# First unit of a hybrid decoder step: order of loads, set-up products and state-space tables

## What was changed

B is loaded ahead of x. VectorE's set-up (setup_q) and the first product of B come ahead of its two squares of x, two more products ahead of the scaling, the last behind it. TensorE makes taps and input tables after the fourth of its eight u products; the first input piece comes ahead of gate 0, and input piece 3 and output pieces 0 and 1 ahead of gate 4. The Toeplitz tiles stand at gates 0 to 3 instead of 1 to 4. ScalarE copies the input tables ahead of u_pool, makes the scan's factor tables at gates 1 and 4 instead of 3 and 5, and copies output pieces 0 and 1 (and issues their transfers) before gate 4. No computation is added or removed.

```diff
--- before.py
+++ after.py
@@ -122,21 +122,25 @@
         for c in range(8):
             if c == 2 and ffn >= 0:
                 yield ("norm", "n2", ffn)
+            if c == 4 and v == 0:
+                yield from tables(0, "taps0", "bin0", "bin1", "taps1", "bin2", "bin3")
             if c % 2 == 0:
                 yield ("w", "u", v, c // 2)
             yield ("p", "u", v, c)
 
     yield ("norm", "n1", 0)
     yield from mixer_head(0, -1)
-    yield from tables(0, "taps0", "bin0", "bin1", "taps1", "bin2", "bin3")
     for m in range(AHEAD):
-        if 1 <= m < 5:
-            yield from tables(0, "toep%d" % (m - 1))
+        if m < 4:
+            yield from tables(0, "toep%d" % m)
+        if m == 4:
+            yield ("p", "y", 0, 0)
+            yield ("p", "y", 0, 1)
         yield ("w", "gate", 0, m)
         yield ("p", "gp", 0, m)
         yield ("p", "gs", 0, m)
-    for i in range(4):
-        yield ("p", "y", 0, i)
+    yield ("p", "y", 0, 2)
+    yield ("p", "y", 0, 3)
     for m in range(AHEAD):
         yield ("p", "yp", 0, m)
     yield from mixer_tail(0)
@@ -459,9 +463,9 @@
     def sp_program(e):
         e.dma_start(out=sA[:], in_=ssmA_d[:, 0]).then_inc(s_inA, 16)
         e.dma_start(out=kk[:], in_=kvec_d).then_inc(s_kc, 16)
+        e.dma_start(out=sB[:], in_=ssmB_d[:, 0]).then_inc(s_inB, 16)
         for m in (0, 1, 2, 6):
             e.dma_start(out=X[0][:, m, 0:TBP], in_=x_tT[m * 128:(m + 1) * 128, 0:TBP]).then_inc(s_x[0][m], 16)
-        e.dma_start(out=sB[:], in_=ssmB_d[:, 0]).then_inc(s_inB, 16)
         e.dma_start(out=vecs[:], in_=vecs_d).then_inc(s_vec, 16)
         e.dma_start(out=sC[:], in_=ssmC_d[:, 0]).then_inc(s_inC, 16)
         e.dma_start(out=ddiag[:], in_=ddiag_d[:, 0]).then_inc(s_inD, 16)
@@ -686,6 +690,13 @@
             for c in range(first, 8):
                 if c == 2:
                     stats("n2", ffn)
+                if c == 4 and v == 0:
+                    tap_tile(0, 0)
+                    bin_tile(0, 0)
+                    bin_tile(0, 1)
+                    tap_tile(0, 1)
+                    bin_tile(0, 2)
+                    bin_tile(0, 3)
                 wt = weights("u", v, c // 2, 256)
                 pt = main("u", v, c)
                 for k in range(KT):
@@ -817,22 +828,18 @@
         e.wait_ge(s_init, 4)
         stats("n1", 0)
         head(0, -1)
-        tap_tile(0, 0)
-        bin_tile(0, 0)
-        bin_tile(0, 1)
-        tap_tile(0, 1)
-        bin_tile(0, 2)
-        bin_tile(0, 3)
+        bin_piece(0, 0)
         for m in range(AHEAD):
-            if 1 <= m < 5:
-                toep_tile(0, m - 1)
+            if m < 4:
+                toep_tile(0, m)
+            if m == 4:
+                bin_piece(0, 3)
+                out_piece(0, 0)
+                out_piece(0, 1)
             gates(0, m, "gp")
             gates(0, m, "gs")
-            if m in (0, 2, 3):
-                bin_piece(0, (0, 0, 1, 2)[m])
-        out_piece(0, 0)
-        out_piece(0, 1)
-        bin_piece(0, 3)
+            if m < 2:
+                bin_piece(0, m + 1)
         out_piece(0, 2)
         out_piece(0, 3)
         for m in range(AHEAD):
@@ -1099,27 +1106,32 @@
         turn_cosines(0)
         for t in range(4):
             u_ssm(0, t)
+        for i in range(4):
+            bin_out(0, i)
         for g in range(4):
             u_pool(0, g)
-        for i in range(4):
-            bin_out(0, i)
+
+        def y_half(h):
+            for i in range(2 * h, 2 * h + 2):
+                y_out(0, i)
+                if i == 0:
+                    for t in range(4):
+                        e.wait_ge(s_u8[t], 128)
+                e.wait_ge(s_y8, i + 1)
+                for g in range(4, 8):
+                    e.dma_start(out=gyT[16 * g:16 * g + 16, i, :, 0:CH], in_=U8[:, 8 * i + g, 0:CH]).then_inc(s_gyl[i], 16)
+
         for m in range(AHEAD):
-            if 1 <= m < 5:
-                toep_out(0, m - 1)
-            if m == 3:
+            if m < 4:
+                toep_out(0, m)
+            if m == 1:
                 factors(0, 0)
-            elif m == 5:
+            if m == 4:
                 factors(0, 1)
+                y_half(0)
             gate_out(0, m, 0)
             gate_out(0, m, 1)
-        for i in range(4):
-            y_out(0, i)
-            if i == 0:
-                for t in range(4):
-                    e.wait_ge(s_u8[t], 128)
-            e.wait_ge(s_y8, i + 1)
-            for g in range(4, 8):
-                e.dma_start(out=gyT[16 * g:16 * g + 16, i, :, 0:CH], in_=U8[:, 8 * i + g, 0:CH]).then_inc(s_gyl[i], 16)
+        y_half(1)
         tail(0)
         for u in range(NU):
             v = u + 1
@@ -1669,17 +1681,18 @@
 
         setup_phases(0)
         turn_phases(0)
+        setup_q(0)
+        setup_product(0, 0, 0, "B")
         square("n1", 0, 6)
         square("n1", 0, 7)
-        setup_q(0)
+        setup_product(0, 0, 1, "B")
+        setup_product(0, 1, 0, "B")
         e.wait_ge(s_vec, 16)
         e.tensor_scalar(out=psc2[:], in0=vecs[:, V_PSC:V_PSC + 16], scalar1=2.0, scalar2=None, op0=ALU.mult).then_inc(s_dc, 1)
         tick()
         for m in range(KT):
             scale("n1", 0, m)
-        for h in range(2):
-            for part in range(2):
-                setup_product(0, h, part, "B")
+        setup_product(0, 1, 1, "B")
         taps_out(0, 0)
         taps_out(0, 1)
         for h in range(2):
```

## The program it belongs to

```python
h = rmsnorm(x, norm1_g[l])
proj = h @ w_in[l]                      # u_pool | u_ssm | gate_pool | gate_ssm
dt = exp(log_dt);  ab = exp(lam * dt);  q = (ab - 1) / lam      # complex, per state
bb = q * B                              # the B side of the S5 recurrence
h_t = ab * h_{t-1} + bb @ u_t           # 32 groups of 16 channels, 64 states each
y_s = Re(C @ h_t) + D * u
y_ssm = glu_out(gelu(y_s))
y_pool = pool_mixer(u_pool)             # windows 2, 4, 8, 16
x = x + (sigmoid(gate_pool) * y_pool + sigmoid(gate_ssm) * y_ssm) @ w_out[l]
x = x + conv_ffn(rmsnorm(x, norm2_g[l]))
```

## The kernel as it stood

| what | value |
|---|---|
| time before, median of 3 (range) | 1749.79 us (1749.01 to 1750.22) |
| the profiled execution: its own time, its span | 1749.58 us, 1747.9 us |
| spans of the 8 cores | 1742.4 to 1747.9 us |
| busy share of TensorE, VectorE, ScalarE, GpSimd | 94%, 63%, 33%, 10% |
| TensorE products of pooled output 3 to 5 of unit 0 start | 123.06 us |
| VectorE's wait for TensorE before the fourth input piece (at 93.06 us) | 1.57 us |
| first TensorE work of the feed-forward part of unit 0 | 204.25 us |

### Profiler output for the unedited kernel

The page is one execution under the profiler, slowest core; times in us unless marked ns, Lnnn a source line. Parts: engine busy times, 40 slices in busy tenths (PEclk is TensorE's granted clock), DMA queues, the critical chain, the costliest instruction groups (busy, mean ns, idle before and its releaser), DMA issues.

```text
span 1747.9 us, 31358 instructions; the slowest of 8 cores (1742.4 to 1747.9 us)
## 1 busy us (share of the span) xinstructions
PE 1640.2 (94%) x11609; PEld 1060.0 (61%) x11616; DVE 1102.4 (63%) x1567; ACT 576.0 (33%) x758; POOL 183.0 (10%) x350
## 2 busy tenths in 40 slices
PE   4949999999999999999999999999899999989996
PEld 2625666666666665566666666666566666655664
DVE  6876688344688588568744568734558855556633
ACT  4713333114333225543302433312333321323321
POOL 1001011110011110001011001111001111001110
PEclk9969999999999999999999999999999999999998
DMA  8818666996666797475699476676857678745663
GB/s 173 143 17 161 111 106 105 170 196 105 111 118 106 135 196 161 73 119 103 102 184 205 79 120 106 109 136 104 206 95 125 107 121 145 156 73 98 109 114 101
DMA packets 123251, 218.75 MB, mean 125 GB/s; under 512 B 64288, under 2 KB 64928, under 8 KB 123040
## 3 DMA queue, kind: packets, MB, share of 16 engines
q0 software_dynamic: 49824, 167.79, 57.5%
q1 hardware_dynamic: 70256, 47.15, 10.5%
q10 hardware_dynamic: 3024, 1.81, 0.4%
HBM read 357.36 MB, written 19.41 MB: 216 GB/s over the span
## 4 chain that ended last, share of the span: by engine, by line
PE 78%; DVE 11%; DMA 5%; issue 3%; ACT 3%; DVEq 0%; SPq 0%; ACTq 0%; POOL 0%; POOLq 0%
PE pm L880 16%; PE pm L904 15%; PE pm L885 15%; PE pm L746 10%; PE pm L762 5%; PE pm L693 5%; PE pm L809 3%; PE pside L667 2%; PE pm L682 2%; PE pm L797 2%; DVE cb L1188 1%; DVE T L1185 1%; ACT Toep L959 1%; DVE h L1188 1%; DVE sc L1185 1%
## 5 line engine op out<-in xcount | busy, mean ns | idle before, releaser
L880 PE MATMUL pm<-h,wr 128*128 128x346 bf16 (+1 forms) x2080 | 332.1, 311 | 5.1 <-DVE a_ff L1185 5.1
L885 PE MATMUL pm<-h,wr 128*128 128x344 bf16 (+1 forms) x2080 | 328.7, 310 | 0.0
L1188 DVE SCALAR_TENSOR_TENSOR cb<-pm,vecs,cb 128x688 f32<-128x688 f32 (+1 forms) x264 | 247.7, 938 | 103.5 <-ACT cb L1145 64.0
L904 PE MATMUL pm<-a_ff,wr 128*128 128x344 bf16 (+1 forms) x2112 | 311.7, 310 | 0.5 <-DMA wr<-down_tiles 0.5
L904 PEld LDWEIGHTS pm<-a_ff,wr 128*128 128x128 bf16 x2112 | 206.2, 98 | 104.3 <-issue 0.8
L880 PEld LDWEIGHTS pm<-h,wr 128*128 128x128 bf16 x2080 | 198.3, 97 | 115.4 <-issue 10.2
L885 PEld LDWEIGHTS pm<-h,wr 128*128 128x128 bf16 x2080 | 201.9, 97 | 106.5
L746 PE MATMUL pm<-h,wr 128*128 128x344 bf16 (+1 forms) x1536 | 243.1, 312 | 6.0 <-ACT tz L1070 2.5
L1161 ACT ACTIVATE cb<-cb 128x688 f32<-128x688 f32 (+1 forms) x132 | 103.2, 782 | 309.4 <-DVE cb L1188 309.3
L746 PEld LDWEIGHTS pm<-h,wr 128*128 128x128 bf16 x1536 | 150.2, 98 | 86.8 <-issue 9.4
L1145 ACT ACTIVATE cb<-pm,vecs 128x688 f32<-128x688 f32 (+1 forms) x132 | 122.3, 927 | 109.1 <-PE pm L880 93.3
(11 more groups left out here) (179 smaller groups left out, 1438.9 us busy)
## 6 DMA issues: line engine op xcount, KB each, us to landing
wr<-up_tiles POOLq DMA_DIRECT2D x132, 512.0 KB, 5.3
wr<-down_tiles POOLq DMA_DIRECT2D x66, 512.0 KB, 7.1
wr<-gate_tiles POOLq DMA_DIRECT2D x48, 512.0 KB, 7.5
wr<-u_tiles POOLq DMA_DIRECT2D x24, 512.0 KB, 5.2
wG<-glu_tiles POOLq DMA_DIRECT2D x48, 256.0 KB, 10.9
wr<-out_tiles POOLq DMA_DIRECT2D x24, 512.0 KB, 5.8
scrx<-X SPq DMA_DIRECT2D x16, 344.0 KB, 13.4
X<-scrx SPq DMA_DIRECT2D x16, 344.0 KB, 21.2
```

The costliest lines, as they stand in the source:

```text
L880: ins = e.matmul(p_g[:, hi, 0:n + 2], lhsT=wt[:, k, 0:128], rhs=h2[:, k, hi * n:hi * n + n + 2], start=k == 0, stop=k == KT - 1)
L885: ins = e.matmul(p_v[:, hi, 0:n], lhsT=wt[:, k, 128:256], rhs=h2[:, k, 2 + hi * n:2 + hi * n + n], start=k == 0, stop=k == KT - 1)
L904: ins = e.matmul(pt[:, hi, 0:n], lhsT=wt[:, f % 16, :], rhs=a_ff[:, k, hi * n:hi * n + n], start=k == 0, stop=k == FT - 1)
L1188: return e.scalar_tensor_tensor(out=out, in0=a, scalar=s, in1=c, op0=op0, op1=op1)
```

## Forecast, written ahead of the run

VectorE was taken to pace the first unit up to the gate merge: 6.3 us gained at the C products, 5.7 at the scan, 7.0 with the fourth input piece; likeliest gain 7.5, so 1742.3 us, range 1738.5 to 1747.0.

## Timing with the edit

Run time stayed within half a per cent, down by 0.37%.

The changed kernel takes 1743.65 us, against 1750.12 us before (medians of six runs each): ratio 0.9963, 95% interval 0.9950 to 0.9976, 6.5 us faster. The profiled execution took 1742.7 us.

The account below looks back on a forecast made before the run.

Parts of the forecast that it names:

- the main term of the sum: VectorE, unit 0: squares 1.4 us later, scaling near 31.3 us, yet C products near 47.4 instead of 53.74, 6.3 us gained.
- the price put on VectorE's wait for the scan's factor table: First scan, unit 0: removing VectorE's wait of about 3 us would raise the gain from 7.0 to 9.6 us.
- the fourth input piece: VectorE, before the merge: the piece ahead of gate 4 takes back most of a 1.57 us wait, making the gain 7.0.
- B ahead of x costs x little: Loads at the start: B ahead of x delays x by no more than the squares' 1.4 us.
- The factor table is still waited for: First scan: table expected near 73 us behind the second Toeplitz copy; VectorE waits about 3 us, gain there 5.7 us.
- The way to no gain that was named: Scaling 2.9 us later and held accumulators delay ScalarE's copies until the chain runs through them; time then about 1752 us.
- Output pieces ahead of gate 4 are worth next to nothing: TensorE, unit 0: output pieces 0 and 1 move into its idle time and are worth nothing themselves.
- if the table comes in time, it is 9.6: First scan, unit 0: with the factor table ready in time, the gain would be 9.6 us instead of 7.0.
- the stretch behind the merge: The 40 us of GLU and output after the gate merge, which could give back gain; no amount was put on it.

## Afterwards

### Why the prediction was right

The forecast was 1742.3 us for a measured 1743.65, and the main term of the sum is the one that the runs show. One side step missed, the price put on VectorE's wait for the scan's factor table, and the closeness of the number, to 1.3 us, is in part luck, as said at the end of this section.

**Main cause: three parts that work only together.** VectorE's chain in unit 0 (set-up, B products, squares and scaling of x, taps, C products, scans, pooling) sets the start of the gate merge, and the end follows it. The C products in this chain come right behind the taps, which TensorE makes. With taps and input tables made after the fourth u product instead of after the eighth, they wait for less of the u stage; that only helps if the B products are done by then, and they are because VectorE's set-up and a B product run in the 8.5 us in which it had waited for x; and that needs B, loaded ahead of x. After the change the last B product ends at 42.2 us and the fourth u product at 45.1 us, and VectorE stands 3.5 us for the taps. The C products start at a mean of 46.9 us instead of 52.8, the merge at 113.9 instead of 120.9, and the first feed-forward product at 194.0 instead of 202.0; the mean span of the cores falls by the same 8.0 us. Take out one part and the C products start at most 0.3 us earlier than before: at 56.6 us with the tables behind the u stage, 53.1 with VectorE's old order, 52.4 with B loaded behind x. The times were 1754.9 us beside 1751.6 for the kernel before; 1752.1 beside 1751.6; and 1747.8 beside 1749.6. What the last one keeps is in part the gain at the fourth input piece, which is apart from the three.

**Squares and scaling later, C products 6.3 us earlier.** This was the main term, with the squares put 1.4 us later and the scaling at 31.3 us. Measured on the slowest cores: squares 1.8 us later, scaling at 31.69, the end of the fourth u product at 45.06 us for a forecast of 45.0, C products at 47.26 us for a forecast of 47.4. The gain is 6.5 us.

**B ahead of x costs x little.** It was said to cost no more than 1.4 us. In VectorE's old order the squares came at 21.4 us with B first and at 20.5 with B last: 0.9 us. The prediction did not price the other side, which is the larger one: with B last and the new order the set-up stands 7.29 us on core 1 and the C products start a mean of 5.5 us later. The Trainium skill, DMA: Bandwidth & Descriptors, says under "Issuing engines are not separate DMA queues" that transfers started by different engines run on the same 16 DMA engines. No run here moves a load to another engine. Within SyncE's own queue, B took a mean of 11.5 us from issue to landing ahead of x, and 15.9 and 16.3 us behind it.

**The factor table is still waited for.** Its arrival was put near 73 us, with about 3 us of waiting and 5.7 us of gain left at the scan. The scan started at 72.31 us after 2.59 us of waiting, as long as before: the gain there is 6.5 us. The way to no gain that was named, ScalarE's copies running late, came only so far: its second Toeplitz copy, which the table stands behind, starts at 66.88 us instead of 66.38.

**The fourth input piece.** Most of a wait of 1.57 us was to go. It is 0.24 us now, and the gain at the merge is 7.8 us on the slowest cores, 7.1 in the mean, for a forecast of 7.0. From scan to merge the mean falls from 43.1 to 41.8 us. No run took the place of this piece apart from the new order of gates and Toeplitz tiles around it.

**Output pieces ahead of gate 4 are worth next to nothing.** With them back behind gate 5 the kernel took 1743.9 us beside 1751.6 for the kernel before, and TensorE's wait for the merge was 5.3 to 6.8 us instead of about 10. Shown, within the 0.7 us by which the first feed-forward product moved.

**What failed: "if the table comes in time, it is 9.6".** This side step took the length of a wait for its price. With the table made one gate earlier the wait was gone, but the merge came only 1.5 us earlier: ScalarE's Toeplitz copies hold the gates, and so the fourth input piece, close behind. At the first feed-forward product nothing was left (194.2 against 194.0 us); the kernel took 1742.6 us beside 1751.6, which does not tell it from the changed kernel (ratio 0.9947, interval 0.9928 to 0.9966, against 0.9963, 0.9950 to 0.9976). The forecast gain of 7.5 us stood 0.5 above the 7.0 of the chain, and no other term was given for it.

**What the sum left out: the stretch behind the merge and the cores.** The stretch was taken as fixed. From merge to output product it took a mean of 36.9 us before and 36.0 after, which makes the mean gain of 7.1 into 8.0 us. With it goes TensorE's granted clock in the 10 us from the merge: 0.62 or 0.63 on six of the eight cores before and 0.74 on two, 0.72 to 0.78 on seven after and 0.62 on one. That the clock is the cause was not tested. The slowest core sets the time, and which one it is differs: at the first feed-forward product the slowest core after was 9.9 us ahead of the slowest before (194.32 against 204.25), and lost 3.0 us of that later on (1546.7 us from there to the end against 1543.7). So 8.0 us in the mean are 6.9 between the slowest cores of the two profiles and 6.5 between the medians. The interval of the ratio allows 4.2 to 8.8 us and does not tell these apart. That 7.0 us at the merge come near the 6.5 in the end rests on two things that the sum left out, 0.9 us for it and 1.5 against, which nearly cancel; that is luck and not part of its reasoning.

### What to carry to other kernels

A wait is a place to put work only if the operands are there and if the next engine takes the result earlier: load order, order on the waiting engine and the place of the consumer's step have to move together, and with one of them left out the rest can measure as nothing or as a loss (at the C products 0.3 us earlier, 0.4 later and 3.8 later than before, against 5.8 earlier with all three). Price the removal of a wait by what stands second at that point and at every later join, not by the wait's length. On several cores look at the mean of each step over the cores as well as at the slowest one; over five executions of the changed kernel the mean span of the cores was 1736.7 to 1737.8 us, the slowest core 1739.1 to 1743.9.

### What was not expected of the hardware

TensorE's granted clock falls to half around its long wait and is back only after the merge. The kernel before on core 5 and the changed one on core 0, in three stretches of 10 us, two ahead of the merge and one from it (busy times of PE, PEld, DVE, ACT and POOL, then granted clock, DMA share, GB/s):

```profile
99.90:109.90 10.00, 5.41 (x52) 2.57 (x52) 8.41 (x15) 1.16 (x2) 0.00 (x0) 0.50 0.08 16
109.90:119.90 10.00, 0.73 (x2) 0.14 (x2) 8.65 (x14) 0.33 (x1) 0.00 (x0) 0.50 0.13 22
119.90:129.90 10.00, 8.70 (x37) 4.00 (x38) 6.54 (x10) 1.49 (x2) 0.53 (x1) 0.63 0.03 3
```

```profile
92.90:102.90 10.00, 7.06 (x76) 4.19 (x73) 8.41 (x15) 4.03 (x6) 0.00 (x0) 1.00 0.16 28
102.90:112.90 10.00, 0.53 (x2) 0.13 (x2) 8.65 (x15) 0.22 (x1) 0.00 (x0) 0.54 0.13 22
112.90:122.90 10.00, 8.77 (x46) 4.42 (x47) 7.80 (x11) 1.49 (x2) 1.04 (x2) 0.78 0.16 26
```

Neither core waited for GLU weights. The first 80 GLU products of the stretch:

```profile
123.39 14.62 PE L762 MATMUL pm<-gyT,wG 128*128 128x344 bf16 x80
```

```profile
116.33 13.25 PE L773 MATMUL pm<-gyT,wG 128*128 128x344 bf16 x80
```

At a mean granted clock of 0.63 (part of the time at 1.2, part at 2.4 GHz) they took 1.4 us longer than at 0.78, and gate 6 came 22.7 us after the merge instead of 21.3. In stretches of 1 us the granted clock is 0.50 up to 126.9 us and 1.00 from 127.9 on in the first, 7 to 8 us after the merge, and 0.50 up to 116.9 and 1.00 from 117.9 on in the second, 4 to 5 us after it. So the moment at which the clock comes back can be worth a microsecond on a core. It differs between cores of one execution: the mean over the 10 us from the merge is 0.62 on core 1 after and 0.78 on core 0. The Trainium skill, TensorE: Matmul & The Clock Gate, Part 1, lists an idle state at 1.2 GHz and a busy one at 2.4 GHz. The values of 0.50 and 1.00 around the wait agree; those between are averages over a stretch in which the clock changed.
